# A fused decoder layer in fp32: last gate by K chunks and column halves, three Gelu tiles in one go, w_out splits and row scales in another order, first register read moved

**Profile.** How to read it: one execution, slowest core, us unless ns; L and a number is a source line. 1 busy time by engine, 2 the same in 40 slices (tenths; PEclk the granted TensorE clock), 3 DMA queues, 4 the chain that set the end, 5 groups by cost and what they waited for, 6 DMA issues and landing times. The chain is left out here.

```text
span 570.7 us, 10495 instructions
## 1 busy us (share of the span) xinstructions
PE 488.2 (86%) x3917; PEld 326.2 (57%) x3918; DVE 244.9 (43%) x607; ACT 193.8 (34%) x382; POOL 76.7 (13%) x136
## 2 busy tenths in 40 slices
PE   6999999999888899878888989888845688739896
PEld 5888877777546688733444545444322244327785
DVE  4389652659675635781111111111100001157862
ACT  5454257878795111232111111111100011156220
POOL 2000000000000000002233333333321113210000
PEclk9999999999997899988999999999988789869899
DMA  8631404040270700898899999998999999766001
GB/s 318 173 108 41 148 1 148 0 148 2 70 299 1 257 38 37 321 400 351 332 417 423 423 422 414 376 422 337 418 421 427 423 426 423 311 208 254 37 38 74
DMA packets 40697, 141.03 MB, mean 247 GB/s; under 512 B 9920, under 2 KB 10944, under 8 KB 32480
## 3 DMA queue, kind: packets, MB, share of 16 engines
q1 hardware_dynamic: 35584, 131.77, 58.3%
q0 software_dynamic: 4800, 8.41, 3.9%
q10 hardware_dynamic: 288, 0.53, 0.2%
HBM read 136.49 MB, written 11.53 MB: 259 GB/s over the span
## 5 line engine op out<-in xcount | busy, mean ns | idle before, releaser
L889 PE MATMUL ps<-mem 128*32 128x256 f32 x1792 | 110.1, 400 | 28.2 <-DMA mem<-in_w_up_e 22.8
L889 PEld LDWEIGHTS ps<-mem 128*32 128x32 f32 x1792 | 64.6, 115 | 82.5 <-issue 28.4
L1538 DVE TENSOR_TENSOR mem<-mem,ps 128x128 f32<-128x128 f32 x28 | 8.1, 288 | 193.2 <-ACT mem L1163 193.2
L903 PE MATMUL ps<-mem 128*32 128x512 f32 x448 | 53.9, 596 | 12.8 <-ACT mem L1165 12.4
L611 PE MATMUL ps<-hi,hi 128*128 128x512 f32 x160 | 64.3, 402 | 0.0
L611 PE MATMUL ps<-hi,lo 128*128 128x512 f32 x160 | 62.5, 391 | 0.0
L611 PE MATMUL ps<-lo,hi 128*128 128x512 f32 x160 | 62.4, 390 | 0.0
L1163 ACT ACTIVATE mem<-ps 128x128 f32<-128x128 f32 x28 | 7.8, 278 | 116.4 <-PE ps L889 116.4
L1168 ACT ACTIVATE mem<-ps 128x512 f32 x28 | 16.7, 597 | 63.3 <-PE ps L903 63.3
L530 POOL DMA_INDIRECT mem<-hn_rows,gidx x4 | 4.2, 1043 | 225.8 <-DVE gidx L1509 217.9
L611 PEld LDWEIGHTS ps<-hi,hi 128*128 128x128 f32 x160 | 30.1, 188 | 6.8 <-DVE lo L1241 1.1
(11 more groups left out here) (229 smaller groups left out, 754.2 us busy)
## 6 DMA issues: line engine op xcount, KB each, us to landing
mem<-in_w_gate_e SPq DMA_DIRECT2D x13, 2048.0 KB, 20.7
mem<-in_w_up_e SPq DMA_DIRECT2D x13, 2048.0 KB, 26.1
mem<-in_w_down_e SPq DMA_DIRECT2D x26, 1024.0 KB, 23.2
raw<-in_w_in SPq DMA_DIRECT2D x4, 2048.0 KB, 8.3
mem<-in_w_up_e SPq DMA_DIRECT2D x6, 1024.0 KB, 11.7
mem<-in_w_gate_e SPq DMA_DIRECT2D x6, 1024.0 KB, 10.2
mem<-in_w_down_e SPq DMA_DIRECT2D x12, 512.0 KB, 13.2
raw<-in_w_out SPq DMA_DIRECT2D x2, 2048.0 KB, 7.8
```

The source lines that it names most:

```text
L889: last = mm(ps[0][64 * c + BLK * s:64 * c + BLK * s + BLK, 0:256], xgT[:, k % 4, at:at + BLK], two[s][:, 0:2, k * FF + c * P:k * FF + c * ...
L903: last = mm(ps[2][64 * half + BLK * s:64 * half + BLK * s + BLK, :], aT[:, 64 * c + BLK * s:64 * c + BLK * s + BLK], two[s][:, 2, c * D + ...
```

**Timings so far.**

- median of 3 runs: 566.94 us (566.08 to 569.28)
- the profiled execution: its own time, its span: 572.45 us, 570.7 us
- busy in the span: PE 488.2 us (86%), DVE 244.9 (43%), ACT 193.8 (34%), POOL 76.7 (13%)
- PE, granted clock, mean: 0.952 of full speed

**Computes.**

```python
def reference(x, p, ...):                       # x: 1 x 512 x 1024, all float32
    xn = rms_norm(h, g_mix[i])
    proj = xn @ w_in[i]
    u_a, v_a, q_b, k_b, v_b = jnp.split(proj, [512, 1024, 1536, 2048], axis=-1)
    y_a = rms_norm(mixer_a(u_a, v_a, ...), g_out_a[i])     # Gelu of u and v, spatial gating
    y_b = rms_norm(mixer_b(q_b, k_b, v_b, ...), g_out_b[i])  # causal attention, 8 heads of 64
    h = h + jnp.concatenate([y_a, y_b], axis=-1) @ w_out[i]
    hn = rms_norm(h, g_ffn[i]).reshape(b * s, d)
    h = h + hier_moe(hn, ...)                   # 32 experts of width 256, two per token
    gate = jax.nn.sigmoid(rms_norm(h, g_ple[i]) @ w_ple_gate[i])
    h = h + (p[i] @ w_ple[i]) * gate
```

**Change tried.** Six edits.

1. The last gate takes its K chunks as contiguous blocks of 128 columns (`(k p)`) and no longer as every eighth column (`(p k)`), for the gate matrix, its gain and the transposes. `combine` works by column halves, the transposes of a half wait for that half, and the matmuls of chunks 0 to 3 wait for the first half of the lower part alone. The row scale of tile t moves behind the lower part and the combine of the next tiles.
2. The projection of v (n = 3) and of u (n = 4) are evicted by Copy for tiles 0 to 2; at tile 3 the Gelu is taken in the eviction, and the other three tiles then get their Gelu from SBUF to SBUF.
3. The lower parts of w_out that lay in steps 13 and 14 stand ahead of the lower parts of y_a: one in step 13, three in step 14. The lower rows of y_b move to steps 5, 9 and 14.
4. The row scales of mixer A are computed apart from those of mixer B, with the first two updates between them; the squares of y_b come one K chunk earlier on TensorE.
5. TensorE reads its first round count ahead of `embedding(5)`; the first transposes of gathered rows come ahead of the wait for the last embedding evictions.
6. `scatter` on GpSimd copies its index column ahead of the wait for the rows.

```diff
-    wpg_v = w_ple_gate[0].rearrange("(p k) n -> p (k n)", k=KD)
+    wpg_v = w_ple_gate[0].rearrange("(k p) n -> p k n", p=P)
...
-                     (g3[:, 2], g_ple[0].rearrange("(p k) -> p k", k=KD)),
+                     (g3[:, 2], g_ple[0].rearrange("(k p) -> p k", p=P)),
...
             def scatter(r, b):
-                pool.wait_ge(ya_ready_moe, r + 2)
                 pool.tensor_copy(scol[:, b:b + 1], sidx[:, bass.ds(r, 1)]).then_inc(column_ready, 1)
                 pool.wait_ge(column_ready, 1)
                 pool.sem_clear(column_ready)
+                pool.wait_ge(ya_ready_moe, r + 2)
+                pool.sem_inc(ya_taken, 1)
...
-            output_part(0, 1, (4, 5, 6))
+            output_part(0, 1, (4, 5))
             squares_of_y_b()
-            output_part(0, 1, (7,))
+            output_part(0, 1, (6, 7))
...
             embedding(4)
+            pe.wait_ge(idx_ready, 1)
+            first_rounds = pe.value_load(regs[0:1, 0:1], min_val=1, max_val=S // BLK)
             embedding(5)
             embedding(6)
             embedding(7)
-            pe.wait_ge(idx_ready, 1)
...
+            transposes_of_rows(0)
             pe.wait_ge(pw_ready, 2 * NT)
-            first_rounds = pe.value_load(regs[0:1, 0:1], min_val=1, max_val=S // BLK)
-            transposes_of_rows(0)
...
             def transposes_of_result(t):
-                pe.wait_ge(h2_ready, 2 * t + 2)
-                if t:
-                    pe.wait_ge(hplo_ready, t)
-                rows = h[:, t].rearrange("p (a k) -> p k a", k=KD)
-                for j in range(KD):
-                    last = nc.tensor.transpose(ps[4 + j // 4][:, j % 4 * P:j % 4 * P + P], rows[:, j], ident[:, :])
-                last.then_inc(rt_done, 1)
+                for part in range(2):
+                    pe.wait_ge(h2_ready, 4 * t + 2 * part + 2)
+                    if t:
+                        pe.wait_ge(hplo_ready, 2 * t - 1 + part)
+                    for j in range(4):
+                        last = nc.tensor.transpose(ps[4 + part][:, j * P:j * P + P],
+                                                   h[:, t, (4 * part + j) * P:(4 * part + j) * P + P], ident[:, :])
+                    last.then_inc(rt_done, 1)
...
-                    if half == 0:
-                        pe.wait_ge(hplo_ready, t + 1)
...
                     for k in range(KD):
+                        if half == 0 and k % 4 == 0:
+                            pe.wait_ge(hplo_ready, 2 * t + k // 4 + 1)
...
             def evict(n, t):
-                e_.activation(chunks[c][:, t], ps[4 + m % 2][:, :], ACT.Gelu_apprx_tanh if c < 2 else ACT.Copy,
+                e_.activation(chunks[c][:, t], ps[4 + m % 2][:, :], ACT.Gelu_apprx_tanh if n > 2 and t == 3 else ACT.Copy,
                               scale=rs[:, 0, t:t + 1]).then_inc(proj_ev, 1)
+                if n > 2 and t == 3:
+                    for t2 in range(3):
+                        act_e.wait_ge(proj_ev, n * NT + t2 + 1)
+                        e_.activation(chunks[c][:, t2], chunks[c][:, t2], ACT.Gelu_apprx_tanh).then_inc(gelu_done, 1)
...
+                if s == 13:
+                    lower_out(4)
+                if s == 14:
+                    for n in (5, 6, 7):
+                        lower_out(n)
                 if s in (13, 14):
                     lower_tile(2 * (s - 13))
                     lower_tile(2 * (s - 13) + 1)
-                if s % NT == 1 and s > 4:
-                    lower_rows(s // NT - 1)
-                if s in (11, 15):
-                    sum_of_squares((s - 7) // 4)
+                if s in (5, 9, 14):
+                    lower_rows((s - 5) // 4)
+                if s == 11:
+                    sum_of_squares(1)
...
-                if s in (13, 14):
-                    lower_out(2 * (s - 13) + 4)
-                    lower_out(2 * (s - 13) + 5)
+            sum_of_squares(2)
             lower_rows(3)
             sum_of_squares(3)
+            dve.wait_ge(sa_done, NT)
+            rsqrt(rsab[:, 0], ssab[:, 0], DA, NT)
+            link(update(0, 0, 3))
+            link(update(1, 0, 3))
             dve.wait_ge(sb_done, 1)
             v.tensor_copy(ssab[:, 1], ps[6][:, 0:NT]).then_inc(sb_read, 1)
             dve.wait_ge(sb_read, 1)
-            dve.wait_ge(sa_done, NT)
-            rsqrt(rsab[:, :, :].rearrange("p a t -> p (a t)"), ssab[:, :, :].rearrange("p a t -> p (a t)"), DA, 2 * NT)
+            rsqrt(rsab[:, 1], ssab[:, 1], DA, NT)
...
             def combine(t):
-                for k in range(2):
-                    v.scalar_tensor_tensor(out=h[:, t], in0=yg[t][:, k], scalar=cw[:, k, t:t + 1], in1=h[:, t],
-                                           op0=ALU.mult, op1=ALU.add).then_inc(h2_ready, 1)
+                for half in range(2):
+                    c = slice(half * 512, half * 512 + 512)
+                    for k in range(2):
+                        v.scalar_tensor_tensor(out=h[:, t, c], in0=yg[t][:, k, c], scalar=cw[:, k, t:t + 1],
+                                               in1=h[:, t, c], op0=ALU.mult, op1=ALU.add).then_inc(h2_ready, 1)
...
             for t in range(NT):
                 lower_result(t)
...
                         lower_gate(n)
-                row_scale(t)
                 if t:
+                    row_scale(t - 1)
                     finish(t - 1)
+            row_scale(NT - 1)
             finish(NT - 1)
```

More of the change, by code:

```diff
@@ L284, in hybrid_layer @@
         qk_ready = sem("qk_ready")
+        gelu_done = sem("gelu_done")
         v_ready = sem("v_ready")
@@ L336, in hybrid_layer @@
         y_free = sem("y_free")
+        ya_taken = sem("ya_taken")
         xg_landed = sem("xg_landed")
@@ L465, in _ @@
             sp.wait_ge(block_done, end)
-            wpg_kn = wpg_v.rearrange("p (k n) -> p k n", k=KD)
             def load_wpg(b):
-                sp.dma_start(wpg[:, :, 512 * b:512 * b + 512], wpg_kn[:, :, 512 * b:512 * b + 512])\
+                sp.dma_start(wpg[:, :, 512 * b:512 * b + 512], wpg_v[:, :, 512 * b:512 * b + 512])\
                     .then_inc(ld_wpg[b], 16)
@@ L1093, in _ @@
                     upper_y_b(s // NT - 1)
-                if s % NT == 2 and s > 4:
-                    squares_y_b(s // NT - 1)
+                if s in (6, 10, 15):
+                    squares_y_b((s - 6) // 4)
                 if 5 <= s < 9:
@@ L1187, in upper_result @@
             def upper_result(t):
-                act_e.wait_ge(rt_done, t + 1)
                 if t >= 2:
@@ L1191, in upper_result @@
                 for b in range(2):
+                    act_e.wait_ge(rt_done, 2 * t + b + 1)
                     e_.activation(hp_hi[:, t % 2, 4 * b:4 * b + 4], ps[4 + b][:, :].rearrange("p (k t) -> p k t", k=4),
@@ L1278, in squares_of_chunk @@
                 dve.wait_ge(proj_ev, n * NT + t + 1)
+                if n == 3 and t < 3:
+                    dve.wait_ge(gelu_done, t + 1)
                 link(v.tensor_tensor(sqs, chunks[c][:, t], chunks[c][:, t], ALU.mult))
@@ L1318, in mixed @@
                 dve.wait_ge(mix_done, g + 1)
+                if g == 0:
+                    dve.wait_ge(gelu_done, 6)
                 u = u_a[:, :, g * P:g * P + P]
@@ L1347, in lower_out, with update @@
                                        op0=ALU.mult, op1=ALU.subtract).then_inc(wolo_ready, 1)
+            def update(n, w, count):
+                t, half = n // 2, n % 2
+                cols = h[:, t, half * 512:half * 512 + 512]
+                bank = ((2, 0), (5, 3))[n][w] if n < 2 else 2 * (n % 2) + w
+                dve.wait_ge(wo_done, count)
+                return v.scalar_tensor_tensor(out=cols, in0=ps[bank][:, :], scalar=rsab[:, w, t:t + 1], in1=cols,
+                                              op0=ALU.mult, op1=ALU.add)
             row_max(0)
@@ L1418, in masks @@
                 return v.tensor_tensor(Mb[:, t], M[:, 0, t], M[:, 1, t], ALU.add)
[L1420 to L1427, removed]
             for t in range(NT - 1):
                 n = 2 * t
-                link(update(n, 0, 2 * n + 1 if t else 3))
+                if t:
+                    link(update(n, 0, 2 * n + 1))
                 if t:
@@ L1436, in _ @@
                     raw_logits(t - 1)
-                link(update(n + 1, 0, 2 * n + 3))
+                if t:
+                    link(update(n + 1, 0, 2 * n + 3))
                 update(n + 1, 1, 2 * n + 4).then_inc(h_ready, 1)
@@ L1545, in combine @@
                 dve.wait_ge(ld_yg[t], 16)
-                for k in range(2):
-                    v.scalar_tensor_tensor(out=h[:, t], in0=yg[t][:, k], scalar=cw[:, k, t:t + 1], in1=h[:, t],
-                                           op0=ALU.mult, op1=ALU.add).then_inc(h2_ready, 1)
-                    dve.wait_ge(h2_ready, 2 * t + k + 1)
+                for half in range(2):
[3 more added lines that the diff above has]
+                                               in1=h[:, t, c], op0=ALU.mult, op1=ALU.add).then_inc(h2_ready, 1)
```

(3 more changed lines are left out.)

**After the run.** New time over old: 0.9918, so faster.

| | before | after |
|---|---|---|
| median of 7 runs | 566.94 us (565.72 to 569.45) | 563.3 us (560.93 to 563.99) |
| ratio, 95% interval | | 0.9918 (0.9895 to 0.9941) |
| the profiled execution: its own time, its span | 572.45 us, 570.7 us | 563.88 us, 562.1 us |
| granted clock of PE, mean | 0.952 | 0.956 |
| busy ACT, DVE, PE | 193.8, 244.9, 488.2 us | 181.1, 248.1, 484.4 us |

The spans of the two traces differ by 8.6 us, nearly twice that: the trace before is of an execution of 572.45 us, longer than each of the seven timed ones.

What follows compares the result with a forecast made beforehand. TensorE was taken to bound every stage touched, so only its gaps and the low clock after them could be won: 4.2 + 2.8 + 0.6 + 0.4 = 8.0 us, 566.9 to 558.9 us; predicted 559.0 us, range 554.5 to 563.5.

Steps and rivals of the forecast that it cites:

- The gate gives 4.2 us: Last gate: moving the row scale behind tile 1's lower part closes a 2.24 us TensorE gap; 4.2 us with clock and head start.
- the low clock behind the gap: Last gate, after the 2.24 us gap: clock 0.85 in ten microseconds, about 1.5 us lost.
- The first half of the lower part releases four K chunks, and that head start helps: Last gate: the first half alone releases four chunks; this head start is counted within the stage's 4.2 us.
- The earlier split of w_out gives 2.8 us in attention: Attention, step 14: of TensorE's 3.16 us wait for probabilities, 2.3 us is won, plus 0.5 us for the clock.
- Taking the Gelu of three tiles in one go is worth zero: Attention: spared ScalarE table loads of 1.28 us each hardly delayed TensorE, and three extra passes at step 10 cost as much: zero.
- The row scale of B, computed later, hides behind the p transfer: zero: After attention: B's row scales follow two updates, about 1.3 us later, but hide behind the p transfer: zero.
- The first transposes of gathered rows, ahead of the wait for the embedding evictions, give 0.6 us: First routing round: transposes stop waiting 1.64 us for embedding evictions, but the register read delays embeddings; 0.6 us is left.
- The early copy of the scatter's index gives 0.4 us: Last scatter: copying the index early takes about half of its 0.87 us: 0.4 us.
- the prediction had them shift as a whole: Expert rounds: the stretch is bound by transfers and shifts as a whole, with no term of its own in the sum.

**Why the prediction was right or wrong.**

The forecast was 559.0 us, 8 us faster, range 554.5 to 563.5 us. Measured: 563.3 us, ratio 0.9918 (0.9895 to 0.9941), 3.6 us by the medians and 4.6 us by the ratio. The direction was right and the time inside the range, by 0.2 us, but the sum was nearly twice too large. That the time still fell inside owes something to luck: terms that were too large (attention, the row scales) stood beside one that was too small (routing).

**The main cause of the gain is the edit of the last gate, and in it the place of the row scale.** With that edit alone the kernel before ran at a ratio of 0.9944 (0.9923 to 0.9965), 3.2 us faster. With that edit alone taken out of the change, 0.9974 (0.9944 to 1.0003) was left, 1.5 us for all five others. With only the row scale put back in its old place the ratio was 0.9965 (0.9941 to 0.9989), so 2.7 us of the gate's part hang on that one order (0.47%, known to 0.33%, or 1.9 us). The mechanism was the one forecast: VectorE computed 12 small operations of a row scale, not needed for several us, ahead of the lower part that TensorE stood 2.24 us for. In the timeline before, the first and the last of the 12, and the lower part:

```profile
525.97 0.15 DVE L1220 TENSOR_SCALAR ss<-ss 128x1 f32<-128x1 f32 x1
...
528.09 0.16 DVE L1226 SCALAR_TENSOR_TENSOR rs<-rt,rs 128x1 f32<-128x1 f32 x1
...
528.40 1.29 DVE L1570 TENSOR_TENSOR hp_lo<-ps,hi 128x512 fp32r<-128x512 f32 x2
```

**Point by point.**

- *The gate gives 4.2 us.* Right in mechanism; the size may have been too large. The stretch from the first to the last gate matmul went from 49.8 to 45.9 us in the traces, but the timed ratios give 3.2 us, known to 1.2 us. The 1.5 us that the prediction set aside for the low clock behind the gap are not lost in every execution: with the row scale put back, a standstill of 1.82 us was followed by a full clock.
- *The first half of the lower part releases four K chunks, and that head start helps.* Little between tiles: from the kernel without the gate edit to the one with all of it but the new place of the row scale lie 0.5 us, known to 2.2 us and so not told from zero. In the trace of the change the lower part of tile 1 is written from 521.75 to 523.03 us and TensorE reaches tile 1 at 522.89 us, so once the row scale is out of the way a wait for both halves would cost about 0.2 us, an estimate from these starts. Ahead of tile 0 the halves show more: from the first addition of expert rows to the first gate matmul, five of the six traces with halves need 5.0 to 5.3 us, against 6.1 and 6.2 us in the two without. The sixth, with the gate edit alone, needed 6.2 us too, so this gain is not there in every execution.
- *The earlier split of w_out gives 2.8 us in attention, 2.3 us of standstill and 0.5 us of clock.* **This is the step that failed most, the term of the sum that was mis-sized.** The standstill of 3.16 us did go. With the order put back the last attention matmul started 1.6 us later, not 2.8 us, and the time rose by 0.12% only, 0.7 us, known to 1.9 us, which is not told from zero and leaves 2.8 us out. A standstill of 1.43 us came one step later, because three splits of 3.67 us together and the lower parts of y_a stood ahead of the probabilities of step 15. The low clock moved with it: 0.66 of full speed from 170 to 180 us before; after, 0.90 there and 0.93 in the ten microseconds behind. Where it did not fall, in the execution without the gate edit, the first output matmul of y_b started at 183.4 us against 186.1 us before, 2.7 us sooner: the forecast size comes with a full clock behind the new standstill, and four of the five traces with the new order did not have it.
- *Taking the Gelu of three tiles in one go is worth zero.* Wrong by 0.7 us. It spared 12 of 16 table loads of 1.28 us in attention, and ScalarE was 12.7 us less busy, but TensorE had hardly waited for it. In step 10 three passes of 1.66 us together stand ahead of copies that TensorE does wait for: 0.90 us. With the Gelu of u taken tile by tile again, y_a was transposed 0.7 us sooner, 0.1 us from where it was before the change. The prediction had named the three passes and set them off against loads that cost nothing.
- *The row scale of B, computed later, hides behind the p transfer: zero.* Wrong by 0.6 us in the trace. The p transfer landed before the second scale and the updates behind it were done, so TensorE waited 0.92 us for h. With both scales computed together again the wait vanished, the matmul started 0.6 us sooner, and the ratio was 0.9888 (0.9865 to 0.9912) against 0.9918, a difference not told from zero. In the execution without the gate edit p landed so late that no such wait is seen.
- *The first transposes of gathered rows, ahead of the wait for the embedding evictions, give 0.6 us.* Too small, by the traces. From the last index matmul to these transposes the six traces with the edit need 9.1 to 9.4 us against 10.5 and 10.6 us without it: about 1.3 us. The register read that was to eat more than half of the 1.64 us took about 0.3 us at most. No kernel had this edit alone.
- *The early copy of the scatter's index gives 0.4 us.* Right, by the traces: from the start of the last expert matmul to the last scatter it is 2.2 or 2.3 us in the six with the edit and 2.6 us in the two without. No kernel had this edit alone.

The traces of the change against the prediction's terms read, for attention 0.9 us instead of 2.8 (first output matmul of y_b at 185.2 us against 186.1), for the scales a loss of 0.6, for routing a gain of 1.3, for the scatter 0.4: 2.0 us for the five edits, where timing gives 1.5 us and the forecast had 3.8 us. The gate adds 3.2 us where the forecast had 4.2 us. The 1.5 us are known to 1.7 us, which leaves the forecast 3.8 us out.

**Why two traces misled.** The spans of the two traces differ by 8.6 us, which would have borne the forecast out. The rest against 4.6 us is not of the change. The kernel before with the gate edit alone has the same code up to the gate, yet its last output matmul started at 237.6 us against 239.2 us, and its expert rounds, first to last matmul, took 228.4 us against 230.5 us. Over the eight traces these rounds took 228.1 to 230.8 us, a spread wider than most of the edits are worth; the prediction had them shift as a whole.

On table loads the Trainium skill, "ScalarE: Activation LUTs", section "What ACT_TABLE_LOAD costs", states about 1283 ns for the load and a drain that brings every switch to about 2.66 us. The trace before agrees on the load and shows no such drain: in this timeline the load starts 0.01 us after the last activation ends, and the next activation starts 1.30 us after the load's start. The measurement decides, and 1.3 us is the price of a switch here.

```profile
95.74 2.56 ACT L979 ACTIVATE hi<-raw,g 128x512 fp32r<-128x512 f32 x4
98.31 1.28 ACT L1004 ACT_TABLE_LOAD   x1
99.61 0.69 ACT L1004 ACTIVATE mem<-ps,rs 128x512 f32<-128x512 f32 x1
```

**What to carry to other kernels.**

On an in-order engine, look ahead of each operation that the bottleneck waits for, and move out whatever is needed later; that order was worth 2.7 us here (known to 1.9 us), while splitting the same hand-over into halves was not told from nothing by the time. When work is moved, follow the next two waits of the bottleneck as well: three splits put into one step removed a standstill of 3.16 us and made one of 1.43 us. Work that saves time on an engine the bottleneck does not wait for should not be bunched where it does: 12 table loads spared gave nothing, and three passes together cost 0.7 us.

**What the hardware showed that was not expected.**

The fall of TensorE's clock behind a standstill of one or two microseconds does not follow from the kernel alone. The clearest pair is in attention: the changed kernel, and the same without the gate edit, have one code up to there and the same standstill of 1.43 us. Behind it the granted clock was 0.80 and then 0.86 over two stretches of 5 us in the one, and 1.00 in both in the other; the eight transposes that follow took 1.61 us and 1.09 us.

From 190 to 195 us TensorE stands 1.6 to 2.0 us in every one of these kernels. The stretch behind it in the kernel before:

```profile
195.00:200.00 5.00, 5.00 (x20) 4.03 (x20) 3.54 (x14) 1.48 (x4) 0.00 (x0) 0.66 0.20 81
```

in the same code of the kernel with the gate edit alone:

```profile
195.00:200.00 5.00, 5.00 (x28) 4.18 (x27) 3.43 (x14) 2.10 (x4) 0.00 (x0) 1.00 0.15 61
```

and in the changed kernel:

```profile
195.00:200.00 5.00, 5.00 (x21) 4.04 (x20) 3.54 (x14) 1.99 (x4) 0.00 (x0) 0.66 0.00 0
```

Over the eight traces the granted clock there was 0.66 three times, 0.71, 0.87 and 1.00 three times. The 0.71 and the 0.87 are the same fall, begun before 195 us: with the stretch from 190 us counted in (0.95 and 0.79), five traces lose 1.7 us each (in the kernel before, 5 us times 0.34), and three lose nothing. That is about as much as each of the smaller edits is worth. The standstills differ a little as the p transfer lands sooner or later (1.92 us in the kernel before, 1.7 us with the gate edit alone), so their length may play a part here; in the attention pair it cannot. A fraction such as 0.66 mixes the two levels of 1.2 and 2.4 GHz: matmuls of 128x512 start 0.43 us apart at the one and 0.23 us apart at the other. The Trainium skill, "TensorE: Matmul & The Clock Gate", section "Part 1: The HAM clock gate (the "warmup" mystery)", states that the clock was measured in these two states only, and that the moment at which it rises at a kernel's start varies from run to run of one kernel. The traces agree with the two states by the 0.43 us and 0.23 us; that one code sees different clocks they show behind a standstill, with 0.80 and 1.00 in the attention pair. So what a standstill costs is its own length and, only in part of the executions, the clock behind it, which a single trace cannot tell.
